# The opening of a hybrid decoder step: row loads in two, dt and the first v tile interleaved, large row loads and softplus moved later, filler transposes on TensorE

**Profiler page.** How to read it: one execution, slowest core, us unless ns; L and a number is a source line. 1 busy time by engine, 2 the same in 40 slices (tenths; PEclk the granted TensorE clock), 3 DMA queues, 4 the chain that set the end, 5 groups by cost and what they waited for, 6 DMA issues and landing times.

```text
span 1501.9 us, 22013 instructions
## 1 busy us (share of the span) xinstructions
PE 1412.1 (94%) x8520; PEld 825.1 (55%) x8521; DVE 586.4 (39%) x1280; ACT 381.4 (25%) x643; POOL 207.1 (14%) x304
## 2 busy tenths in 40 slices
PE   7999999999999999989989999989999889999996
PEld 6988888889998443433434434433443433434432
DVE  6778897876543252222113112212231222113214
ACT  6557777665321320100001001000100100001002
POOL 4034544536800000000000000000000000000000
PEclk9999999999999999999999999999999999999998
DMA  8435555554454789999999999998999999999996
GB/s 268 145 92 150 158 175 162 168 168 140 154 158 163 323 356 396 425 429 428 429 429 428 429 428 429 429 429 361 425 426 431 428 427 430 428 429 430 426 425 242
DMA packets 125742, 495.33 MB, mean 330 GB/s; under 512 B 7293, under 2 KB 95421, under 8 KB 100025
## 3 DMA queue, kind: packets, MB, share of 16 engines
q1 hardware_dynamic: 87616, 471.75, 77.7%
q10 hardware_dynamic: 35904, 18.88, 4.3%
q0 software_dynamic: 2160, 3.87, 0.8%
HBM read 483.13 MB, written 11.34 MB: 329 GB/s over the span
## 4 chain that ended last, share of the span: by engine, by line
PE 65%; DMA 28%; DVE 3%; SPq 1%; ACT 1%; issue 1%; POOL 1%; DVEq 0%; ACTq 0%; POOLq 0%
DMA ring_b<-in_w_gu 25%; PE bank L1430 18%; PE bank L1526 8%; PE bank L1252 7%; PE bank L922 5%; PE bank L931 4%; PE bank L903 3%; PE bank L1367 3%; PE bank L927 2%; PE bank L924 2%; PE bank L1268 2%; DMA ring<-in_w_gu 1%; PE bank L1161 1%; PE bank L1581 1%; DMA ring<-in_w_down 1%
## 5 line engine op out<-in xcount | busy, mean ns | idle before, releaser
L1430 PE MATMUL bank<-ring_b,xe 128*64 128x512 f32 x1248 | 342.7, 612 | 36.7 <-DMA ring_b<-in_w_gu 36.7
L1430 PEld LDWEIGHTS bank<-ring_b,xe 128*64 128x64 f32 x1248 | 113.2, 140 | 250.3 <-issue 249.6
L1430 PE MATMUL bank<-ring,xe 128*64 128x512 f32 x768 | 226.0, 594 | 4.8 <-DMA ring<-in_w_gu 4.6
L1526 PE MATMUL bank<-ring,actT 128*64 128x512 f32 x720 | 213.0, 596 | 0.0
L1645 ACT ACTIVATE swi<-swi 128x256 f32<-128x256 f32 x66 | 27.3, 416 | 551.6 <-DVE swi L2604 520.8
L2604 DVE TENSOR_SCALAR swi<-bank 128x256 f32<-128x256 f32 x60 | 25.5, 425 | 313.1 <-PE bank L1430 308.3
L1252 PE MATMUL bank<-rounded,ring_r 128*128 128x320 f32 x912 | 133.8, 308 | 1.7 <-DVE ring_r L2431 1.7
L1252 PEld LDWEIGHTS bank<-rounded,ring_r 128*128 128x128 f32 x912 | 132.8, 188 | 2.8 <-DVE ring_r L2431 2.4
L875 POOL TENSOR_TENSOR kept<-take 128x256 bf16<-128x256 bf16 x15 | 9.2, 613 | 848.5 <-PE bank L1508 848.5
L1430 PEld LDWEIGHTS bank<-ring,xe 128*64 128x64 f32 x768 | 74.6, 137 | 76.3 <-issue 76.3
L1526 PE MATMUL bank<-ring_b,actT 128*64 128x512 f32 x240 | 105.8, 593 | 4.3 <-ACT actT L2028 4.3
(11 more groups left out here) (373 smaller groups left out, 1985.3 us busy)
## 6 DMA issues: line engine op xcount, KB each, us to landing
ring_b<-in_w_gu SPq DMA_DIRECT2D x79, 2048.0 KB, 17.0
ring<-in_w_gu SPq DMA_DIRECT2D x49, 2048.0 KB, 16.7
ring<-in_w_down SPq DMA_DIRECT2D x47, 2048.0 KB, 18.7
ring<-in_w_in SPq DMA_DIRECT2D x32, 1024.0 KB, 5.5
ring_b<-in_w_down SPq DMA_DIRECT2D x15, 2048.0 KB, 14.4
arena<-in_state_ssm ACTq DMA_DIRECT2D x16, 512.0 KB, 5.0
out<-arena ACTq DMA_DIRECT2D x16, 512.0 KB, 3.7
ring<-in_w_branch_ssd SPq DMA_DIRECT2D x8, 1024.0 KB, 5.4
```

The lines of the kernel that those rows point to most:

```text
L1430: mm = pe.matmul(bank[q][side(h), :], xe[:, j, side(h)], moe_slot(2 * i + h, first)[:, 2 * FF * k + 512 * q:2 * FF * k + 512 * q + 512], s ...
L1526: mm = pe.matmul(bank[4 + half][side(h), :], actT[:, f, side(h)], w[:, D * k + 512 * half:D * k + 512 * half + 512], start=False, stop=(f ...
```

**Old kernel.**

| what | value |
|---|---|
| median of 3 runs | 1506.03 us (1503.15 to 1506.78) |
| profiled execution, its own time | 1503.66 us |
| its span in the profile | 1501.9 us |
| TensorE (PE) busy | 1412.1 us, 94% |
| VectorE (DVE) busy | 586.4 us, 39% |
| ScalarE (ACT) busy | 381.4 us, 25% |
| GpSimd (POOL) busy | 207.1 us, 14% |
| chain that ended last, by engine | PE 65%, DMA 28%, DVE 3% |
| largest line of that chain | the DMA into `ring_b` from `in_w_gu`, 25% |

**Reference program.**

```python
def hybrid_layer(x, ...):                     # T = 256 prompt rows + 64 sample rows, D = 1024
    hn = rmsnorm(x, norm_mix)
    proj = hn @ w_in                          # columns: z, x/B/C, dt, u, v, gates
    z, xbc, dt_raw, uv, gates = split(proj)
    dt = softplus(dt_raw + dt_bias)           # then a = -exp(a_log) * dt, cumulative sums by chunk
    y_ssd = rmsnorm(ssd(conv(xbc), dt, ...) * silu(z), gnorm_w)
    u, v = split(gelu(uv))
    y_mlp = u * (tril(w_spatial) @ layernorm(v) + b_spatial)
    h = x + (sig(g_ssd) * (y_ssd @ w_branch_ssd) + sig(g_mlp) * (y_mlp @ w_branch_mlp)) @ w_out
    return h + moe_ffn(rmsnorm(h))            # top 4 of 32 experts, all weights are read
```

**Change tried.** The two 128-row halves of the prompt come in two loads, with a semaphore each. GpSimd's four large loads (spatial weights and three broadcast rows), and with them all that stands behind them on GpSimd, wait until ScalarE has split two weight tiles. TensorE runs filler transposes of the identity into an unused part of bank 1, and takes dt and v tile 0 together, k by k. Softplus stands behind the first Gelu on ScalarE, and further back on VectorE. The places of the turned tiles in PSUM change with it.

```diff
@@ sync
-            sp.dma_start(hid[:, 0:2, :], x_prompt[0].rearrange("(c p) d -> p c d", p=P)).then_inc(x_in, 16)
+            sp.dma_start(hid[:, 0, :], x_prompt[0, 0:P, :]).then_inc(x_in, 16)
+            sp.dma_start(hid[:, 1, :], x_prompt[0, P:2 * P, :]).then_inc(v_out, 16)
@@ gpsimd
+            pool.wait_ge(S["split_hi"], 2)
             pool.dma_start(ws_in, w_spatial[0].rearrange("g t s -> t g s")).then_inc(ws_in_s, 16)
             pool.dma_start(bs_row, b_spatial[0].partition_broadcast(P)).then_inc(ws_in_s, 16)
...
@@ tensor
+            def keep_clock(n):
+
+                for _ in range(n):
+                    turn(bank[1][:, T:T + P], ident[:, :])
+
             pe.wait_ge(S["ident_ready"], 1)
+            keep_clock(24)
             pe.wait_ge(rows_in, 32)
             turn(bank[0][:, 0:KD], nm_rows).then_inc(S["vec_psum"], 1)
             for c in range(3):
+                keep_clock(4)
                 pe.wait_ge(S["hn_ready"], c + 1)
-                for k in (7, 0, 1, 2, 3, 4, 5, 6):
+                for k in (7, 6, 0, 1, 2, 3, 4, 5):
                     mm = turn(turned_rows(k, c), hn[0:rows(c), c, k * P:k * P + P])
...
-            project("dt", 0)
-            project("v", 0)
+            def first_tiles():
...
+                for k in range(KD):
+                    pe.wait_ge(S["hn_hi_ready"], k + 1)
+                    for q in range(2):
+                        if k == 0:
+                            pe.wait_ge(S["split_lo"], q + 1)
+                        w_h, w_l = weights(q, k)
+                        pe.matmul(bank[q][:, 0:T], w_h, hn_hi[:, k, :], start=(k == 0), stop=False)
+                        pe.matmul(bank[q][:, 0:T], w_l, hn_hi[:, k, :], start=False, stop=False)
+                for q in range(2):
+                    for k in range(KD):
+                        if q == 0:
+                            pe.wait_ge(S["hnT_ready"], k + 1)
+                        mm = pe.matmul(bank[q][:, 0:T], weights(q, k)[0], hn_lo[:, k, :], start=False,
+                                       stop=(k == KD - 1))
+                    mm.then_inc(S["proj_ready"], 1)
+
+            keep_clock(3)
+            first_tiles()
             pe.wait_ge(consts, 1)
             pe.wait_ge(vecs_in, 80)
@@ scalar
             square(0)
+            act.wait_ge(v_out, 16)
             square(1)
             root(0)
-            root(1)
             act.wait_ge(rows_in, 32)
             square(2)
+            root(1)
             root(2)
...
             split_tile(0)
+            split_tile(1)
             act.wait_ge(S["vec_ready"], 1)
...
-            for q in range(1, 3):
-                split_tile(q)
+            split_tile(2)
...
+                if m == 0:
+                    split_tile(4)
+                    dt_steps()
                 split_tile(q + 4)
...
@@ vector: split_tile(1) ahead of hn_lo; softplus from behind split_tile(3) to behind
   split_tile(4), its end (scan and differences) from ahead of read_v(0) to behind split_tile(5)
```

More of the change, by code:

```diff
@@ L408, in build @@
         s_new_out = [sem("s_new_out0"), sem("s_new_out1")]
-        v_out = sem("v_out")
+        v_out = sem("second_rows_in_and_v_out")
         cs_out = sem("cs_out")
@@ L515, in turned_rows @@
         def turned_rows(k, c):
-            if k < 7:
-                return bank[2 + k if k < 6 else 1][:, tok(c)]
-            return bank[3][:, T + 128 * (c - 1):T + 128 * (c - 1) + rows(c)] if c else bank[2][:, T:T + P]
+            if k < 6:
+                return bank[2 + k][:, tok(c)]
+            b = 2 * (7 - k) + 2
+            return bank[b + 1][:, T + P * (c - 1):T + P * (c - 1) + rows(c)] if c else bank[b][:, T:T + P]
         def turned_parts(k):
-            if k < 7:
-                return [(slice(0, T), bank[2 + k if k < 6 else 1][:, 0:T])]
-            return [(slice(0, P), bank[2][:, T:T + P]), (slice(P, T), bank[3][:, T:512])]
+            if k < 6:
+                return [(slice(0, T), bank[2 + k][:, 0:T])]
+            b = 2 * (7 - k) + 2
+            return [(slice(0, P), bank[b][:, T:T + P]), (slice(P, T), bank[b + 1][:, T:512])]
         def tok(c):
@@ L908, in half_tile @@
                 n = AT[c]
[L909 to L913, removed]
+                w_h, w_l = ([r[:, k, t * P:t * P + P] for k in range(KD)] for r in (high_of(n), low_of(n)))
                 o = bank[q % 2][:, 0:T]
@@ L916, in half_tile @@
                     pe.wait_ge(S["split_lo"], q + 1)
-                    if q >= 2:
-                        pe.wait_ge(S["proj_read"], q - 1)
+                    pe.wait_ge(S["proj_read"], q - 1)
                     for k in range(KD):
-                        if q < 2:
-                            pe.wait_ge(S["hn_hi_ready"], k + 1)
                         pe.matmul(o, w_h[k], hn_hi[:, k, :], start=(k == 0), stop=False)
@@ L927, in half_tile @@
                         pe.matmul(o, w_l[k], hn_hi[:, k, :], start=False, stop=False)
-                    if q == 0:
-                        pe.wait_ge(S["hnT_ready"], KD)
                     for k in range(KD):
@@ L951, in _, with weights @@
             for c in range(3):
+                keep_clock(4)
                 pe.wait_ge(S["hn_ready"], c + 1)
-                for k in (7, 0, 1, 2, 3, 4, 5, 6):
+                for k in (7, 6, 0, 1, 2, 3, 4, 5):
                     mm = turn(turned_rows(k, c), hn[0:rows(c), c, k * P:k * P + P])
-                    if c == 2 and k < 7:
+                    if c == 2 and k < 6:
                         mm.then_inc(S["hnT_psum"], 1)
-            project("dt", 0)
-            project("v", 0)
+            def first_tiles():
+                def weights(q, k):
+                    if q == 0:
+                        at = slice(k * H, k * H + P)
+                        return ring_r[:, MIX_RING, at], ring_r[:, 0, at]
+                    return high_of(1)[:, k, 0:P], low_of(1)[:, k, 0:P]
+                for k in range(KD):
[8 more added lines that the diff above has]
+                    for k in range(KD):
+                        if q == 0:
+                            pe.wait_ge(S["hnT_ready"], k + 1)
[4 more added lines that the diff above has]
+            first_tiles()
             pe.wait_ge(consts, 1)
@@ L1683, in _ @@
             split_tile(0)
+            split_tile(1)
             act.wait_ge(S["vec_ready"], 1)
             for k in range(KD):
-                act.wait_ge(S["hnT_psum"], min(k, 6) + 1)
-                if k == 7:
-                    act.wait_ge(S["hnT_ready"], 2)
+                act.wait_ge(S["hnT_psum"], min(k, 5) + 1)
+                if k >= 6:
+                    act.wait_ge(S["hnT_ready"], 4 if k == 6 else 6)
                 for at, b in turned_parts(k):
@@ L1699, in _, with dt_steps @@
             split_tile(3)
[L1700 to L1705, removed]
+            def dt_steps():
+                act.wait_ge(S["dt_abs"], 1)
+                fn(dtmp[0:H, 3, :], dtmp[0:H, 2, :], ACT.Exp)
+                fn(small[0:H, 2:3], small[0:H, 1:2], ACT.Exp).then_inc(S["dt_exp"], 1)
+                act.wait_ge(S["dt_u"], 1)
+                fn(dtmp[0:H, 5, :], dtmp[0:H, 4, :], ACT.Ln).then_inc(S["dt_ln"], 1)
             for m in range(8):
@@ L1718, in _ @@
                                   ).then_inc(s_in_full[m], 16)
-                if m == 2:
+                if m == 3:
                     act.wait_ge(S["acum_ready"], 1)
@@ L1728, in read_z @@
                 if i >= 4:
-                    act.wait_ge(v_out, 16)
+                    act.wait_ge(v_out, 32)
                     act.wait_ge(S["mix_psum"], GH)
@@ L2171, in _ @@
             split_tile(3)
[L2172 to L2179, removed]
             def read_v(m):
@@ L2197, in _ @@
             split_tile(4)
+            dve.wait_ge(S["dt_exp"], 1)
+            dve.tensor_scalar(u, dtmp[0:H, 3, :], 1.0, None, ALU.add).then_inc(S["dt_u"], 1)
+            dve.wait_ge(S["dt_u"], 1)
+            link(dve.tensor_scalar(rest, u, -1.0, None, ALU.add))
+            link(dve.tensor_tensor(rest, dtmp[0:H, 3, :], rest, ALU.subtract))
+            link(dve.reciprocal(dtmp[0:H, 7, :], u))
+            link(dve.tensor_tensor(rest, rest, dtmp[0:H, 7, :], ALU.mult))
+            link(dve.tensor_tensor(rest, rest, m, ALU.add))
+            read_v(0)
+            dve.wait_ge(S["ws_psum"], 1)
+            dve.wait_ge(consts, 1)
+            for half in range(2):
+                i = dve.tensor_tensor(wsT[:, 4 * half:4 * half + 4, :],
+                                      bank[4 if half else 7][:, :].rearrange("p (g t) -> p g t", g=4),
+                                      causal[:, 0:P].unsqueeze(1).to_broadcast([P, 4, P]), ALU.mult)
+            i.then_inc(S["ws_ready"], 1)
+            split_tile(5)
             dve.wait_ge(S["dt_ln"], 1)
@@ L2210, in _ @@
                               ).then_inc(S["acum_ready"], 1)
[L2211 to L2219, removed]
             read_v(1)
```

**Predicted.** TensorE's first 36 us were taken to set the whole run's change: of 3.5 us gained, the wait for consts leaves 0.6 us, about half a microsecond expected, so 1505.2 us, range 1501.5 to 1508.5 us.

**Outcome.** About level: a run takes 0.17% more time than it did.

The changed kernel takes 1506.97 us, the median of 20 runs (1505.41 to 1510.83), against 1504.78 us for the kernel before in 20 runs (1502.34 to 1506.89). The ratio is 1.0017 with a 95% interval of 1.001 to 1.0023: slower by 0.17%, which is 2.6 us by the ratio and 2.2 us between the medians.

The account below looks back on a forecast made before the run.

Parts of the forecast that it names:

- the release of TensorE at 23.9 us: Opening: TensorE idles some 3 us for consts, and the constant transposes begin at about 23.9 us against 24.53 us before.
- the half clock behind the idle stretch: TensorE after its wait for consts: the clock may fall to half; named only within the slower case, not in the sum.
- the 0.6 us that were to be gained: Start of the constant transposes, 23.9 against 24.53 us: 0.6 us of the 3.5 us TensorE gain survives.
- TensorE waits for the semaphore `consts`, and most of the gain is lost there.: Before the 27 constant transposes: TensorE idles some 3 us for GpSimd's semaphore, leaving 0.6 of 3.5 us.
- The second split ends at 12.4 us, so consts comes at 23.8 us.: ScalarE and GpSimd: splits from 10.92 us take 0.47 and 1.03 us, then GpSimd's tail takes 11.4 us.
- The first two tiles, dt and v tile 0, end near 21 us.: TensorE opening: 48 matmuls at 0.125 us from near 14 us, some slower, end near 21 instead of 24.5 us.
- From the transposes on TensorE was full, so nothing is recovered.: TensorE from the constant transposes to the wait at 35.38 us: full before the change, so nothing more is recovered.
- the strongest way to a slower end: Idle stretch brings half clock and softplus delays the wsT gate: 3 to 4 us, 1509.5 us; slower by over 0.3%: 0.06.
- Softplus does not delay the gate of the wsT products: VectorE: the softplus chain moves ahead of the wsT products, and its gate should stay near its old place.
- If consts comes early instead, the gain is 3 to 4 us.: Faster case at TensorE's wait for consts: gain 3 to 4 us, about 1502 us; faster by over 0.3%: 0.08.

**Why the prediction was wrong.**

The prediction was no measurable difference: 1505.2 us, "about half a microsecond" faster by its words and 0.8 us below the 1506.03 us known then. The kernel became slower by 0.17% (1506.97 against 1504.78 us). The main cause is the wait for the second split that the change puts into GpSimd's list. It moves the constants behind it, and with them the semaphore that TensorE waits for, from 19.6 to 26.5 us, and the idle stretch that follows on TensorE brings the clock down to 1.2 GHz. With the wait alone taken out the kernel took 1503.92 us, a ratio of 0.999 to the kernel before, against 1.0017 with it; with the constants put ahead of the wait it took 1503.04 us.

Two terms of the sum failed. The prediction put the release of TensorE at 23.9 us and it came at 26.53 us, 2.6 us later; and the sum held nothing for the half clock behind the idle stretch that it foresaw itself, which cost 3.0 us. The mark for both is TensorE's 64x64 product in front of v tile 3, which starts at 35.38 us before the change and at 40.26 us after it: the 0.6 us that were to be gained, less 2.6 and 3.0 us, make 5.0 us of loss, and 4.88 us were measured. By steps:

- *TensorE waits for the semaphore `consts`, and most of the gain is lost there.* Right, and the mechanism is shown: the chain of waits runs through GpSimd's list, and in the run with softplus put back in its old place, where TensorE had finished dt and v tile 0 2 us sooner, it just waited 3.74 us instead of 1.86 us.
- *The second split ends at 12.4 us, so consts comes at 23.8 us.* This step failed. I took the start of the first weight split on ScalarE and added two durations, as if ScalarE had its data. In the trace of the changed kernel ScalarE stands idle for 2.77 us until the first v weights have landed; that load was issued near 2.95 us and took 10.8 us. The split ran from 13.78 to 14.82 us, GpSimd's loads began at 15.42 us, and 11.06 us later, at 26.48 us, consts came. The length of the tail, from GpSimd's loads to consts, was about right (11.44 us foreseen); its start was 3 us too early.
- *The first two tiles, dt and v tile 0, end near 21 us.* They ended at 24.7 us. The second split stands ahead of the splitting of the rows on ScalarE, so the rows now also wait for the weights: their first part begins at 14.73 us against 13.66 us before the change, and the matmuls at 15.3 instead of the 14 us that I took. A matmul at full clock costs 0.147 us from start to start (28 of them between 16.08 and 20.19 us in the run with softplus put back), not 0.125 us: the 8 in my window of 1 us counted some that only reached into it, and 48 of them are 1 us more. And the clock was at 0.50 in the window from 18 us as before the change, so the fillers did not do what I allowed for. With the clock at 1.00, in the run with softplus put back, the tiles began at 14.85 us and ended at 22.7 us, 1.5 us less than the 9.4 us of the changed kernel.
- *From the transposes on TensorE was full, so nothing is recovered.* Right, but what the half clock loses there is not recovered either, and this step failed by leaving it out: I had named the half clock behind the idle stretch as part of the strongest way to a slower end, gave it little chance and put nothing for it into the sum. It is the larger term: with the stretch filled by 20 transposes, and the semaphore nearly as late as in the changed kernel (26.2 us), the clock was 1.00 and the 64x64 product came at 37.11 us instead of 40.26 us. So of its 4.88 us about 3 us are the clock and 1.7 to 1.9 us the late release.
- *Softplus does not delay the gate of the wsT products (the masked spatial matrices from VectorE, for which the 64x64 product waits).* Right for this kernel, though softplus stood ahead of them before the change too: the product waits for nothing there, and putting softplus back left the ratio at 1.0017. Only once the constants are early does it wait, 0.8 us, for VectorE, and starts at 35.9 to 36.1 us.
- *If consts comes early instead, the gain is 3 to 4 us.* This did not hold either. With the constants ahead of the wait, or the wait gone, the gain was 1.8 and 0.9 us (1503.04 and 1503.92 us against 1504.83 us for the kernel before in runs beside these). The first tiles ended no sooner than before, at 24.5 and 24.7 us. And early constants alone could not bring the 64x64 product forward: in the kernel before it had already waited 0.3 us for VectorE at 35.38 us, at the end of a chain that runs through softplus.

The Trainium skill, page "TensorE: Matmul & The Clock Gate", section "What's actually happening", says that the engine's default is the lower clock and that activity releases it, at a point that varies from run to run. The runs agree: where the clock had fallen to 0.50 in the first tiles, it came back to 1.00 while they ran, between 19.4 and 20.2 us in four traces of changed kernels. Whether it falls there at all varied as well, and why was not found: the same first tiles had a clock of 0.50 from 18 to 20 us in the changed kernel and 1.00 in the run with softplus put back, behind idle stretches of 2.25 and 2.18 us.

What stays open is the size. In the profiled executions the lag is 4.88 us at 40 us and 4.1 us at the end (spans of 1506.0 and 1501.9 us), while the medians differ by 2.2 us. That of before took 1.1 us less than its median and that of after 0.8 us more, which covers the difference of 1.9 us. On the way the two traces differ by further stretches at a low clock, hundreds of us behind the opening: a granted clock of 0.66 from 520 to 525 us before the change, 0.70 from 366 to 370 us after it. They can be priced in the traces. The lag is 4.8 us as far as 360 us, is 6.1 us behind the second of these stretches, and falls to 4.5 us behind the first, where 16 matmuls of the kernel before take 3.58 us (from 521.66 us) and the same ones of the changed kernel 2.02 us (from 527.75 us). The four kernels of the experiments take 2.02 us there too. So the one with the constants ahead of the wait, whose 64x64 product comes 0.5 us later than before, is 0.3 us ahead behind these matmuls. Whether the kernel before loses these 1.6 us in most of its executions is not known, as one of each kernel was traced; so why the opening's 4.9 us come out as 2.2 to 2.6 us, and why the kernels without the late release are a little faster than the kernel before, is not settled.

**What to carry to other kernels.**

An engine's list is one queue: a wait put in front of some loads to spare bandwidth also delays all that stands behind it, so look for the semaphores raised further down, and put the wait behind the last one that others need. When you estimate when such a wait ends, ask when its data lands, not only how long the instructions take; a predicted idle stretch on TensorE should be priced with the half clock behind it as a likely cost and not as a remote one: in the five traces of the changed kernel and its variants, six of the seven idle stretches of 1.7 to 3.8 us ahead of the first tiles or of the constant transposes were followed by a clock of 0.50. Time won ahead of a join with another engine is worth nothing until that engine's path is shorter too.

**What the runs showed of the hardware.**

A wait of 1.86 us on TensorE, in the changed kernel, was enough to be followed by nearly 7 us at 1.2 GHz; 20 transposes of a constant in its place kept 2.4 GHz. The fillers that ended 2.25 us ahead of the first tiles did not keep the clock up. The 2 MB of row loads beside the first weight loads did not delay these by more than 0.4 us: the split of the first v weights began at 13.75 us with them, and at 13.32 to 13.78 us in the four traces in which they came later.
